# A held load, later remainders and row products, a bank ring carried over, and gate steps moved by one in a two-block transformer kernel

### What is the reference?

```python
m = jax.nn.silu(cond) @ w_ada + b_ada                       # first block: 6 vectors of 1024, two layers
o = jnp.concatenate([global_attention(...), fourier_mix(fb), window_attention(...)], axis=-1)
x = x + gt1 * (o @ w_out[l])
x = x + gt2 * swiglu(rms_norm(x, g_ffn[l]) * (1 + sc2) + sh2, w_gate[l], w_up[l], w_down[l])
...
x = rms_norm(x, g_final)                                    # between the blocks

h = rmsnorm(x, norm_g)                                      # second block
proj = h @ w_in                                             # 8388 columns
ya, yb, yc = moba_attention(...), dsa_attention(...), dilated_mixture(...)   # each times silu of its gate
gates = jax.nn.sigmoid(m_g).reshape(bsz, seq, 3, D_MODEL)
merged = gates[:, :, 0] * (ya @ w_br_a) + gates[:, :, 1] * (yb @ w_br_b) + gates[:, :, 2] * (yc @ w_br_c)
x = x + merged @ w_out
```

### What does the change do?

It has five parts.

- Held load: the first load of `w_out` in the first block waits in addition until every adaLN unit before it has been used. All later loads stand behind it in the queue.
- Remainders later: in the second block's attention the weight split after step 0 and the one after step n + 3 are left to the next step of the loop (n is the number of steps), so that they come behind the work of that next step. On TensorE, `wout1` begins before the last three pairs of heads and the last Fourier part have their remainders, and waits for these ahead of its second half.
- Row products later: four products over the residual rows (the norm between the blocks) and the rounding of the masks go from ahead of the second block's projection to behind its second column block.
- Bank ring: `wout2` no longer starts its bank ring anew; it goes on where the merge stopped, in both TensorE's and VectorE's program.
- Gate steps: the five steps that carry two half groups become 8 to 12, from 7 to 11.

```diff
-HALF_GATES = [(1, 1) if i in (7, 8, 9, 10, 11) else (0, 1) if i == 18 else (1, 0) for i in range(19)]
+HALF_GATES = [(1, 1) if i in (8, 9, 10, 11, 12) else (0, 1) if i == 18 else (1, 0) for i in range(19)]
...
+        behind_ada = {}
...
             if step in ("wout1", "wout2"):
                 tiles = tiles_of(l) if step == "wout1" else X
+                if step == "wout1":
+                    behind_ada[len(units)] = plan_count.now(ada_half)
...
                 if u >= RING:
                     sp.wait_ge(*units[u - RING][1])
+                if u in behind_ada:
+                    sp.wait_ge(ada_half, behind_ada[u])
                 for dst, src in loads:
...
-            def wout(tiles, lhs, merged=False, in_last={}):
-                pj[0] = 0
+            def wout(tiles, lhs, merged=False, in_first={}, in_last={}):
+                if not merged:
+                    pj[0] = 0
...
-                         in_front=in_last if hf else {})
+                         in_front=in_last if hf else in_first)
...
                 if step == "wout1":
-                    pe.wait_ge(mix_split, pairs_until("att1", l))
-                    pe.wait_ge(mixT_ready, c.now(mixT_ready))
+                    pe.wait_ge(mix_split, pairs_until("att1", l) - 3)
+                    pe.wait_ge(mixT_ready, c.now(mixT_ready) - 1)
+
+                    def last_mixed():
+                        pe.wait_ge(mix_split, pairs_until("att1", l))
+                        pe.wait_ge(mixT_ready, c.now(mixT_ready))
+
...
-                    wout(tiles_of(l), lambda n, t: mixT(n, P * t, P * t + P, False), in_last=in_last)
+                    wout(tiles_of(l), lambda n, t: mixT(n, P * t, P * t + P, False), in_first={(1, 0): last_mixed},
+                         in_last=in_last)
...
                 low_pairs((2, 3), banks, SEQ, lambda k: gain(l, k))
                 c.next(rstd_ready, 2)
-                if l:
-                    return
+
+            def rows_normed():
+
                 for t in X:
                     dve.wait_ge(first_root, t + 1)
                     for hf in range(2):
...
                         if t == 1 and not first:
                             n_used[0] += 1
                             split_ahead()
+                            if b == 1 and l == 0:
+                                rows_normed()
+                                dve.wait_ge(masks_loaded, 16)
+                                own(dve.tensor_copy(masks2r[:, :, :, :], masks2), masks_rounded)
...
-                        split_ahead()
+                        if i not in (0, n + 3):
+                            split_ahead()
...
             def wout(tiles, gated):
-                pj[0] = 0
+                if gated:
+                    pj[0] = 0
...
-                    if l == 0:
-                        dve.wait_ge(masks_loaded, 16)
-                        own(dve.tensor_copy(masks2r[:, :, :, :], masks2), masks_rounded)
                     proj(SECOND_BLOCKS, jobs2, False, l)
```

### Where does the old version spend its time?

One profiled execution on the slowest core, in us unless ns is written; L12 is line 12 of the kernel. 1 busy time (PEld: TensorE's weight loads), 2 busy tenths in 40 slices (PEclk: granted clock), 3 DMA queues, 4 the chain that ended last, 5 costly groups with the idle time before them and its releaser, 6 DMA issues.

```text
span 1605.5 us, 23813 instructions
## 1 busy us (share of the span) xinstructions
PE 1538.0 (96%) x9443; PEld 1268.4 (79%) x9443; DVE 935.6 (58%) x1315; ACT 672.3 (42%) x1051; POOL 327.1 (20%) x267
## 2 busy tenths in 40 slices
PE   5999899999999999999999999899999999999997
PEld 3765458988888888875789998789988878898886
DVE  2745436345434456855466667788634667874356
ACT  3445444311212212535443333654454546455553
POOL 1226521100000000416200000421145211203431
PEclk9999999999999999999999999999999999999999
DMA  8437742233233232338645554645423445462342
GB/s 326 160 105 252 270 109 79 79 105 98 85 105 95 88 106 79 106 125 311 168 133 187 184 184 151 201 154 177 152 86 119 155 152 180 150 189 86 117 138 88
DMA packets 168992, 234.22 MB, mean 146 GB/s; under 512 B 8977, under 2 KB 116537, under 8 KB 168769
## 3 DMA queue, kind: packets, MB, share of 16 engines
q1 hardware_dynamic: 168896, 232.90, 45.0%
HBM read 231.83 MB, written 1.05 MB: 145 GB/s over the span
## 4 chain that ended last, share of the span: by engine, by line
PE 85%; DVE 7%; ACT 3%; DMA 2%; POOL 2%; issue 1%; SPq 0%; POOLq 0%; DVEq 0%; ACTq 0%
PE psum L713 23%; PE psum L715 23%; PE psum L714 23%; PE psum L988 3%; PE psum L1021 3%; PE psum L1008 2%; PE psum L728 2%; DVE wl L1689 2%; DMA raw<-in_w_ada 2%; PE psum L993 1%; ACT wh L1289 1%; PE psum L916 1%; DVE smax L1976 1%; PE psum L848 1%; POOL work L2412 1%
## 5 line engine op out<-in xcount | busy, mean ns | idle before, releaser
L1689 DVE TENSOR_TENSOR wl<-raw,wh 128x2048 fp32r<-128x2048 f32 (+1 forms) x170 | 388.0, 2282 | 255.8 <-ACT wh L1583 150.1
L713 PE MATMUL psum<-hTh,wh 128*128 128x256 f32 (+1 forms) x1376 | 429.0, 312 | 10.4 <-DVE hTl L1797 3.8
L714 PE MATMUL psum<-hTl,wh 128*128 128x256 f32 (+1 forms) x1376 | 424.5, 308 | 0.0
L715 PE MATMUL psum<-hTh,wl 128*128 128x256 f32 (+1 forms) x1376 | 424.3, 308 | 0.0
L713 PEld LDWEIGHTS psum<-hTh,wh 128*128 128x128 f32 x1376 | 263.6, 192 | 27.4 <-issue 7.0
L714 PEld LDWEIGHTS psum<-hTl,wh 128*128 128x128 f32 x1376 | 263.7, 192 | 12.9
L715 PEld LDWEIGHTS psum<-hTh,wl 128*128 128x128 f32 x1376 | 263.8, 192 | 12.5
L1583 ACT ACTIVATE wh<-raw 128x2048 fp32r<-128x2048 f32 x62 | 118.9, 1917 | 364.5 <-PE psum L715 364.5
L1289 ACT ACTIVATE wh<-raw 128x2048 fp32r<-128x2048 f32 (+2 forms) x108 | 202.4, 1874 | 117.2 <-PE psum L715 111.5
L713 PE MATMUL psum<-wh,hTh 128*128 128x512 f32 (+3 forms) x576 | 221.9, 385 | 14.7 <-DVE hTl L1797 6.1
L2412 POOL TENSOR_SCALAR work<-work,share 128x256 f32<-128x256 f32 (+4 forms) x118 | 168.0, 1435 | 297.8 <-DVE share L1992 297.7
(11 more groups left out here) (185 smaller groups left out, 1833.2 us busy)
## 6 DMA issues: line engine op xcount, KB each, us to landing
raw<-in_w_in SPq DMA_DIRECT2D x54, 1024.0 KB, 4.9
raw<-in_w_ada SPq DMA_DIRECT2D x48, 1024.0 KB, 5.9
raw<-in_w_gate SPq DMA_DIRECT2D x22, 1024.0 KB, 5.1
raw<-in_w_up SPq DMA_DIRECT2D x22, 1024.0 KB, 5.2
raw<-in_w_down SPq DMA_DIRECT2D x22, 1024.0 KB, 4.8
raw<-in_w_in SPq DMA_DIRECT2D x16, 768.0 KB, 4.4
raw<-in_w_out SPq DMA_DIRECT2D x8, 1024.0 KB, 4.9
raw<-in_w_out SPq DMA_DIRECT2D x16, 384.0 KB, 7.6
```

The source lines that it names most:

```text
L713: pe.matmul(o, left[0], right[0], start=first, stop=False)
L714: pe.matmul(o, left[0], right[1], start=False, stop=False)
L715: return pe.matmul(o, left[1], right[0], start=False, stop=last)
L1689: dve.tensor_tensor(wl[:, w % SPLIT, 0:m], raw[:, u % RING, 0:m], wh[:, w % SPLIT, 0:m].bitcast(F32), ALU.subtract).then_inc(lo_ready, 1)
```

### How long did it take before?

| what | value |
| --- | --- |
| time, median of 3 runs | 1604.14 us (1603.93 to 1605.23) |
| profiled execution: time, span | 1607.49 us, 1605.5 us |
| PE busy | 1538.0 us (96%) |
| PEld busy | 1268.4 us (79%) |
| DVE busy | 935.6 us (58%) |
| ACT busy | 672.3 us (42%) |
| POOL busy | 327.1 us (20%) |
| granted TensorE clock, mean | 0.993 of full speed |
| HBM read | 231.83 MB, 145 GB/s over the span |

### What did the forecast say?

TensorE was taken as busy 96% of the span, so only its idle gaps, about 67 us, could be won. The terms summed to 13.9 us, taken as 12, giving 1592 us, range 1587 to 1599.

### What happened to the run time?

Run time stayed within half a per cent, down by 0.36%.

The changed kernel takes 1598.55 us (median of 8 runs, 1597.35 to 1600.49) against 1604.1 us: ratio 0.9964, 95% interval 0.9954 to 0.9975. It is 5.6 us faster, where 12 us were forecast. Its profiled execution took 1598.63 us with a span of 1596.8 us, close to its median. That of the kernel before, from which the forecast was made, took 1607.49 us, 3.4 us above its own median; this turned out to matter.

The account below looks back on a forecast made before the run.

Parts of the forecast that it names:

- Held load, what it saves: Last adaLN unit: TensorE's wait, 3.5 us, goes, plus about 1 us of half-clock matmuls behind it.
- Held load, what it costs: First w_out rounding: ScalarE waits for the later-issued transfer, about 1.5 us back, and 0.5 us in layer 1.
- Last remainders waited for four times: Twice ahead of wout1, twice in the merge: TensorE's waits for the last hTl, 5.7 us, all go; 5.5 us won.
- Bank ring: Start of wout2, first bank still unread: two gaps of 1.2 us each go, 2.4 us won.
- Row products and mask rounding: TensorE's 3.0 us wait for a weight remainder: perhaps 2.5 us won, about 1 us lost on VectorE; net 1.5 us.
- Gate steps and the split after step 0: Per layer, a GpSimd wait of 1.2 us and a ScalarE wait of 0.9 us: half won, 2 us.
- The cut from 13.9 to 12 us for new waits: Whole kernel: the summed gain of 13.9 us is taken as 12 for waits that come up elsewhere.

Follow-up runs that it names:

- two variants of it: The changed kernel, load still held: with the first split one attention step later, 1596.05 us; with the bank ring started anew for wout2, 1600.05 us.

### Why was the prediction wrong?

**The cause, and its size.** The change is 5.6 us faster and not 12 because the held load, forecast to win 2.5 us net, costs about 6 us. With that one wait of SyncE's queue taken out of the changed kernel, it took 1592.42 us instead of 1598.55 us: 6.1 us by the medians, 4.7 us by the ratios to the kernel before, as two of its six runs took 1598 us. The wait alone put into the kernel before made it 8.2 us slower by the medians, 6.6 us by the ratio (1.0041, 1.0028 to 1.0055). The parts other than the held load win 11.9 us together (1604.32 less 1592.42), and the forecast had 11.4 us for them. That these two are so close is partly luck: among the parts there are misses both ways, and about 1 us comes from a place that the forecast did not name.

**Where the time goes.** The same TensorE instruction can be followed through the traces, as both kernels have 9443 matmuls. The table has the start of the matmul of that number, timed from the first matmul, less the same in a second profiled execution of the kernel before (1604.13 us, close to its median); minus is earlier:

| matmul number, place | changed kernel, us | changed kernel without the held load, us |
| --- | --- | --- |
| 63, after start-up | +1.37 | +0.32 |
| 1142, ahead of the last adaLN half, layer 0 | +1.60 | +0.08 |
| 1198, adaLN done | +1.53 | +0.08 |
| 1278, end of attention, layer 0 | +5.30 | -0.58 |
| 1279, wout1 begins | +3.49 | -2.39 |
| 4026, attention of layer 1 | +1.98 | -3.41 |
| 4102, its end | +3.63 | -3.41 |
| 4103, wout1 begins | +2.55 | -4.50 |
| 5500, feed-forward of layer 1 | +2.55 | -4.05 |
| 5800, in the second block's first projection | +0.99 | -6.60 |
| 7238, end of its attention | -0.19 | -7.80 |
| 7239, last branch of the first merge group | -1.97 | -9.58 |
| 7425, second half of wout2 | -2.30 | -9.92 |
| 9184, end of the last attention | -3.40 | -10.97 |
| 9185, last branch of the first merge group | -5.18 | -12.75 |
| 9442, last matmul | -5.39 | -12.98 |

From 1198 to 1278 the changed kernel loses 3.77 us, and without the hold it wins 0.66 us; from 4026 to 4102 it loses 1.65 us against 0. Together that is 6.1 us. The two executions differ by 7.6 us at their last matmul. The rest is 1.5 us ahead of the place where the hold acts (1.60 against 0.08 us at matmul 1142) and 1.0 us in the second block's first projection (5500 to 5800), less some 0.9 us that went the other way in the two feed-forwards. In that projection, from 1003 to 1012 us, the changed kernel was granted 0.62 of the full clock of TensorE and the kernel without the hold all of it. Whether the hold has a part in that clock was not tried.

**Step by step.**

- *Held load, what it saves: forecast 4.5 us (a wait of 3.5 us and 1 us of slow matmuls). Wrong, about nothing.* The forecast read a wait of 3.58 us of TensorE for the last adaLN unit and put it down to the `w_out` transfers behind it. That wait belonged to the one profiled execution, 3.4 us above the median of its kernel. Two further executions of the same kernel had 0.6 and 1.0 us, and the changed kernel without the hold 0.6 us, with `w_out` on the queue all the while. With the hold it was 0.6 us in the changed kernel, 0.5 and 1.2 us in two variants of it, and 2.1 us in the kernel before with the hold alone, so it varies with and without it. The Trainium skill, in "DMA: Bandwidth & Descriptors", section "Two DMAs through the same engine are not ordered", says that within one queue of a DMA engine descriptors start in order. By that rule alone one would expect loads issued later to take little from an earlier one, and the three ordinary executions without the hold agree (0.6, 1.0 and 0.6 us).
- *Held load, what it costs: forecast 1.5 us in layer 0 and 0.5 us in layer 1. Right in kind, wrong in size: 4.4 us and 1.65 us.* ScalarE reached the rounding of the first `w_out` unit 3.2 us after its first transfer was issued (202.86 against 199.68 us), and the unit landed 7.0 us after it (206.66 us). ScalarE stood 3.80 us, and TensorE 3.28 us behind it. In layer 1 ScalarE stood 2.17 us. The forecast had 4 us between the adaLN sum and the rounding, and with 1.5 us of wait this makes a landing of about 5.5 us. Both terms were off. The profile of the kernel before gave 7.6 us as the median from issue to landing of a 384 KB piece of `w_out`. And the 4 us came from an execution in which ScalarE did not wait for `w_out` at all; in two others of the same kernel it already waited 1.7 and 1.4 us, so nothing was left to take up a later landing. The same page of the Trainium skill, section "Anatomy of one DMA — SWDGE (gpsimd) path", fits a transfer from GpSimd as 2.0 us plus its bytes at 436 GB/s; from it one would estimate 4.4 us for this 1 MB unit, which came from SyncE, and the measured 7.0 us decide.
- *The gap also costs clock.* TensorE stood still from 207.3 to 210.6 us. The granted clock was nearly all full up to 210 us, half of it, 1.2 GHz, up to 215 us, and half for part of the next stretch:

```profile
...
206.00:210.00 4.00, 1.32 (x9) 0.72 (x8) 1.40 (x1) 3.34 (x8) 0.69 (x1) 0.97 1.07 239
210.00:215.00 5.00, 4.40 (x17) 3.15 (x18) 3.31 (x10) 3.65 (x11) 0.74 (x1) 0.50 1.06 228
215.00:217.40 2.40, 2.40 (x6) 0.69 (x4) 0.01 (x1) 1.44 (x2) 2.40 (x4) 0.67 1.07 196
...
```

  These are busy times by stretch in the changed kernel (PE, PEld, DVE, ACT, POOL, then the clock, the DMA share and GB/s); TensorE was busy for 1.32 us of the first 4. By the three rows the half clock lasted about 6.8 us in all. Without the hold the granted clock was 1.00 from 205 to 210 us, and TensorE gained 0.66 us in this stage. The slow matmuls fit that a wait of 3.28 us became 3.77 us of lag and these 0.66 us were lost too; their share was not measured apart. The Trainium skill, in "TensorE: Matmul & The Clock Gate", section "What's actually happening", has a gate that lets through all or half of the clock pulses; the 0.50 in the second row agrees.
- *Last remainders waited for four times: forecast 5.5 us. Right, 6.5 us:* 1.81, 1.09, 1.78 and 1.78 us (1278 to 1279, 4102 to 4103, 7238 to 7239, 9184 to 9185, without the hold).
- *Bank ring: forecast 2.4 us. Too much: 0.6 us against the kernel before (0.34 and 0.23 us, 7239 to 7425 and 9185 to 9442, without the hold).* In the changed kernel with the ring started anew, TensorE waited 1.70 us at the start of `wout2`, more than the 1.2 us of the kernel before, and 0.32 us with the ring carried over; but 0.63 us per layer are given back at the second half, where the weights' remainder is not ready, and 0.10 us right behind it. So next to the other parts the ring saves 0.65 us per layer, 1.3 us in all. By time it could not be resolved (ratio 0.9971 with the ring started anew, 0.9964 with it carried over, intervals overlapping). The 1.2 us per layer were read as a gap that ends when a bank is free; behind the bank stood VectorE's next weight split.
- *Row products and mask rounding: forecast 1.5 us. Right in kind and about in size: 1.6 us in the changed kernel (2.55 to 0.99), 2.6 us without the hold (4.05 to 6.60).* The longest wait of TensorE for a weight remainder here fell to 0.9 us. It had been 3.0 us in two executions of the kernel before and 1.1 us in the one of the table, which ran at a clock of 0.58 from 1005 to 1011 us instead. 0.8 us were lost when the moved work delayed a later remainder. The 1 us between the two kernels goes with the clock of this stage, told above.
- *Gate steps and the split after step 0: forecast 2 us. Right, about 2.3 us:* 1.2 us (6.60 to 7.80) and 1.05 us (9.92 to 10.97, with a little of the stages between). The gain is net: in the changed kernel TensorE's waits for ScalarE's `work` grew from 1.2 to 2.7 us over the span.
- *The cut from 13.9 to 12 us for new waits* had no place of its own. The largest new waits came from one part, the held load.

**What stays open.** Between 1279 and 4026 both kernels win 0.9 to 1.5 us against all three executions of the kernel before, at the start of the first feed-forward; the kernel before with the hold alone wins it too. In the second of the three the granted clock there was 0.77 (274 to 278 us). Why it fell in some executions and not in others was not tried, and the forecast had no term for it. The kernel before with the hold alone lost 8.2 us by the medians, not 6.1. In its one trace, against the same second execution, it lost 2.8 us at the last adaLN half (TensorE's wait of 2.1 us), 2.6 and 1.5 us in the attention of layers 0 and 1, and 2.4 us in the feed-forward of layer 1, where the granted clock was 0.57 (817 to 825 us). Why the adaLN wait and the clock differ there stays open.

### What carries over to other kernels?

Ahead of pricing the removal of a wait on a transfer, compare the profiled execution's own time with the median, and profile the kernel a second time: a single long landing need not be a property of the schedule. A load held back does not only free the queue; follow the first reader of what is held, see whether its engine works in order ahead of the critical engine's inputs, and price it with the measured issue-to-landing time of that very transfer. Where a bank or a buffer is freed, ask what the next wait is: here half of the 1.38 us was handed to it.

### What did the runs show of the hardware?

The same load in the same kernel let TensorE wait 3.58, 0.6 and 1.0 us in three executions. One gap of 3.28 us in the attention stage came with about 6.8 us at half clock. A `w_out` unit of 1 MB, in three pieces of 384, 384 and 256 KB, landed 7.0 us after its first issue in the changed kernel, with every adaLN unit ahead of it already used; units in one piece of 1 MB have medians of 4.8 to 5.5 us in the same profile.
